# Weights of a hybrid decoder layer laid out by the host, one contiguous piece a partition

### What is the reference?

```python
h = rmsnorm(x, norm1)                                 # D_MODEL = 1024
q, k, v, z, xbc, dt_raw, g_a, g_b = split(h @ w_in)   # 512, 128, 128, 1024, 1536, 16, 1024, 1024 columns
a_out = sliding_window_attention(q, k, v, sinks)      # 8 heads of 64, 2 key/value heads, window 128
m_out = mamba2(z, xbc, dt_raw, ...)                   # causal conv, scan in chunks of 128, gate by silu(z), norm
merged = sigmoid(g_a) * (a_out @ w_oa) + sigmoid(g_b) * (m_out @ w_ob)
x = x + merged @ w_o
hm = rmsnorm(x, norm2)
x = x + square(relu(hm @ w_up)) @ w_down              # 4096 wide
y = rmsnorm(x, final_norm)                            # outputs also hold the new key/value, conv and scan states
```

### What does the change do?

The host hands over each weight already cut into the pieces that one transfer moves, with the contraction row inside a block of 128 as the partition, and with all that one partition receives side by side. Query, key, value and step columns become one tensor of 784 columns and one transfer in place of eleven, and the two transfers of a quarter of w_oa become one. All are still float32 in HBM and cast by the transfer. The tile wqkv takes the place of wq, wk and wv; the matmuls, their order, and the order of the other transfers stay. The waits for the two groups of pieces become one wait.

```diff
-    w_in = din("w_in", [D, INW])
-    w_oa = din("w_oa", [512, D])
...
+    w_qkv = din("w_qkv", [128, 8, 784])
+    w_z = din("w_z", [128, 8, 1024])
+    w_x = din("w_x", [128, 8, 1536])
+    w_ga = din("w_ga", [4, 128, 8, 256])
+    w_gb = din("w_gb", [4, 128, 8, 256])
+    w_oa = din("w_oa", [4, 128, 4, 256])
+    w_ob = din("w_ob", [4, 128, 8, 256])
+    w_o = din("w_o", [128, 8, 1024])
+    w_up = din("w_up", [8, 128, 8, 512])
+    w_down = din("w_down", [8, 128, 4, 1024])
...
-                        pe.wait_ge(wqk_in, 3, 1)
+                        pe.wait_ge(wqkv_in, "w")
...
-lhsT=wq[:, kc, g, :]
+lhsT=wqkv[:, kc, g * 128:(g + 1) * 128]
...
-                        pe.wait_ge(wv_in, "dt")
...
-                    e.dma_start(out=wk, in_=w_in[:, 512:640].rearrange("(kc p) n -> p kc n", p=128)).then_inc(*wqk_in.up("k"))
-                    wsrc = w_in[:, 0:512].rearrange("(kc p) (kv g d) -> p kc kv g d", p=128, kv=2, g=4)
-                    for g in range(4):
-                        for kv in range(2):
-                            e.dma_start(out=wq[:, :, g, kv * 64:(kv + 1) * 64], in_=wsrc[:, :, kv, g, :]).then_inc(*wqk_in.up(g, kv))
-                    e.dma_start(out=wv[:, :, 0:128], in_=w_in[:, 640:768].rearrange("(kc p) n -> p kc n", p=128)).then_inc(*wv_in.up("v"))
-                    e.dma_start(out=wv[:, :, 128:144], in_=w_in[:, 3328:3344].rearrange("(kc p) n -> p kc n", p=128)).then_inc(*wv_in.up("dt"))
+                    e.dma_start(out=wqkv, in_=w_qkv).then_inc(*wqkv_in.up("w"))
...
-                    e.dma_start(out=wz, in_=w_in[:, 768:1792].rearrange("(kc p) n -> p kc n", p=128)).then_inc(*wz_in.up("wz"))
+                    e.dma_start(out=wz, in_=w_z).then_inc(*wz_in.up("wz"))
...
+            e.dma_start(out=wga[ws], in_=w_ga[qi]).then_inc(*wc_in[ws].up("ga", qi))
+            e.dma_start(out=wgb[ws], in_=w_gb[qi]).then_inc(*wc_in[ws].up("gb", qi))
+            e.dma_start(out=woa[ws], in_=w_oa[qi]).then_inc(*wc_in[ws].up("oa", qi))
+            e.dma_start(out=wob[ws], in_=w_ob[qi]).then_inc(*wc_in[ws].up("ob", qi))
...
-                        e.dma_start(out=wup[ws], in_=w_up[:, p * 512:(p + 1) * 512].rearrange("(kc q) n -> q kc n", q=128)).then_inc(*we_in[ws].up("up", p))
-                        e.dma_start(out=wdn[ws], in_=w_down[p * 512:(p + 1) * 512, :].rearrange("(f q) n -> q f n", q=128)).then_inc(*we_in[ws].up("dn", p))
+                        e.dma_start(out=wup[ws], in_=w_up[p]).then_inc(*we_in[ws].up("up", p))
+                        e.dma_start(out=wdn[ws], in_=w_down[p]).then_inc(*we_in[ws].up("dn", p))
...
+def laid_out(g):
+    def rows(w, kc, n):
+        parts = w.shape[1] // n
+        return np.ascontiguousarray(w.reshape(kc, 128, parts, n).transpose(2, 1, 0, 3))
+    w = g("w_in")[0]
+    q = w[:, 0:512].reshape(D, 2, 4, 64).transpose(0, 2, 1, 3).reshape(D, 512)
+    qkv = np.concatenate([q, w[:, 512:768], w[:, 3328:3344]], axis=1)
...
```

More of the change, by code:

```diff
@@ L206, in phase_A @@
             xt = [A.f32(1024) for _ in range(4)]
-            wq = A.bf(8 * 512).rearrange("p (k g c) -> p k g c", k=8, g=4)
+            wqkv = A.bf(8 * 784).rearrange("p (k c) -> p k c", k=8)
             vcpad = A.bf(16 * 256).rearrange("p (s k c) -> p s k c", s=16, k=2)
@@ L217, in phase_A @@
             junk = A.bf(1024)
-            wk = A.bf(8 * 128).rearrange("p (k c) -> p k c", k=8)
-            wv = A.bf(8 * 144).rearrange("p (k c) -> p k c", k=8)
             thz = [A.bf(512) for _ in range(2)]
@@ L329, in phase_A @@
             nw_in = landed("nw1_in", ["nw"])
-            wqk_in = landed("wqk_in", ["k"] + [(g, kv) for g in range(4) for kv in range(2)])
-            wv_in = landed("wv_in", ["v", "dt"])
+            wqkv_in = landed("wqkv_in", ["w"])
             wz_in = landed("wz_in", ["wz"])
@@ L462, in qkv @@
                             for kc in range(8):
-                                i = e.matmul(bank("q", T, g)[:, 0:n], lhsT=wq[:, kc, g, :], rhs=hT[:, kc, c0:c0 + n], start=(kc == 0), stop=(kc == 7))
+                                i = e.matmul(bank("q", T, g)[:, 0:n], lhsT=wqkv[:, kc, g * 128:(g + 1) * 128], rhs=hT[:, kc, c0:c0 + n], start=(kc == 0), stop=(kc == 7))
                             i.then_inc(*filled.up("q", T, g))
@@ L466, in qkv @@
                         for kc in range(8):
-                            i = e.matmul(bank("k", T)[:, 0:n], lhsT=wk[:, kc, :], rhs=hT[:, kc, c0:c0 + n], start=(kc == 0), stop=(kc == 7))
+                            i = e.matmul(bank("k", T)[:, 0:n], lhsT=wqkv[:, kc, 512:640], rhs=hT[:, kc, c0:c0 + n], start=(kc == 0), stop=(kc == 7))
                         i.then_inc(*filled.up("k", T))
-                        pe.wait_ge(wv_in, "dt")
                         for t in tiles_of(T):
@@ L473, in qkv @@
                             for kc in range(8):
-                                i = e.matmul(bank("v", t)[0:rows, 0:144], lhsT=hT[:, kc, t * 128:t * 128 + rows], rhs=wv[:, kc, :], start=(kc == 0), stop=(kc == 7))
+                                i = e.matmul(bank("v", t)[0:rows, 0:144], lhsT=hT[:, kc, t * 128:t * 128 + rows], rhs=wqkv[:, kc, 640:784], start=(kc == 0), stop=(kc == 7))
                             i.then_inc(*filled.up("v", t))
@@ L478, in qkv @@
                                 for kc in range(8):
-                                    i = e.matmul(bank("kt", t)[0:rows, 0:128], lhsT=hT[:, kc, t * 128:t * 128 + rows], rhs=wk[:, kc, :], start=(kc == 0), stop=(kc == 7))
+                                    i = e.matmul(bank("kt", t)[0:rows, 0:128], lhsT=hT[:, kc, t * 128:t * 128 + rows], rhs=wqkv[:, kc, 512:640], start=(kc == 0), stop=(kc == 7))
                                 i.then_inc(*filled.up("kt", t))
@@ L807, in _ @@
                                     in_=cv[:, :, kv * 64:(kv + 1) * 64].rearrange("s t c -> t s c")).then_inc(*vc_in.up(kv))
-                    e.dma_start(out=wx, in_=w_in[:, 1792:3328].rearrange("(kc p) n -> p kc n", p=128)).then_inc(*wx_in.up("wx"))
+                    e.dma_start(out=wx, in_=w_x).then_inc(*wx_in.up("wx"))
                     for t in range(8, 17):
@@ L833, in build_program @@
         woa = [kview(3584 * j + 3072, 4, 256) for j in range(2)]
-        woa_src = w_oa.rearrange("(kv g d) n -> kv d g n", kv=2, g=4)
-        wc_in = [landed("wC%d_in" % j, [(w, qi) for qi in range(4) if qi % 2 == j for w in ("ga", "gb", "oa0", "oa1", "ob")]) for j in range(2)]
+        wc_in = [landed("wC%d_in" % j, [(w, qi) for qi in range(4) if qi % 2 == j for w in ("ga", "gb", "oa", "ob")]) for j in range(2)]
         def load_quarter(e, qi):
             ws = qi % 2
[L839 to L844, removed]
+            e.dma_start(out=wga[ws], in_=w_ga[qi]).then_inc(*wc_in[ws].up("ga", qi))
+            e.dma_start(out=wgb[ws], in_=w_gb[qi]).then_inc(*wc_in[ws].up("gb", qi))
+            e.dma_start(out=woa[ws], in_=w_oa[qi]).then_inc(*wc_in[ws].up("oa", qi))
+            e.dma_start(out=wob[ws], in_=w_ob[qi]).then_inc(*wc_in[ws].up("ob", qi))
         def phase_B():
@@ L2166, in _ @@
                     load_quarter(e, 1)
-                    e.dma_start(out=wo, in_=w_o.rearrange("(kc p) n -> p kc n", p=128)).then_inc(*wo_in.up("wo"))
+                    e.dma_start(out=wo, in_=w_o).then_inc(*wo_in.up("wo"))
                     for it, (dm, T) in enumerate(IT):
@@ L2240, in _get_program @@
     return _CACHE[key]
+def laid_out(g):
[5 more added lines that the diff above has]
+    qkv = np.concatenate([q, w[:, 512:768], w[:, 3328:3344]], axis=1)
+    oa = g("w_oa")[0].reshape(2, 4, 64, D).transpose(1, 0, 2, 3).reshape(512, D)
+    down = g("w_down")[0].reshape(8, 4, 128, D).transpose(0, 2, 1, 3)
+    return dict(w_qkv=rows(qkv, 8, 784)[0], w_z=rows(w[:, 768:1792], 8, 1024)[0], w_x=rows(w[:, 1792:3328], 8, 1536)[0],
+                w_ga=rows(w[:, 3344:4368], 8, 256), w_gb=rows(w[:, 4368:5392], 8, 256), w_oa=rows(oa, 4, 256), w_ob=rows(g("w_ob")[0], 8, 256),
+                w_o=rows(g("w_o")[0], 8, 1024)[0], w_up=rows(g("w_up")[0], 8, 512), w_down=np.ascontiguousarray(down))
 def make_in_maps(inp):
@@ L2260, in make_in_maps @@
     vecs = np.ascontiguousarray(np.broadcast_to(vecs[None], (128, 4, D)))
-    shared = dict(w_in=g("w_in")[0], w_oa=g("w_oa")[0], w_ob=g("w_ob")[0], w_o=g("w_o")[0], w_up=g("w_up")[0],
-                  w_down=g("w_down")[0], vecs=vecs, cstf=cf, cstb=cbb)
+    shared = dict(laid_out(g), vecs=vecs, cstf=cf, cstb=cbb)
     maps = []
```

### What does the profiler show before the change?

How to read it: one execution, slowest core, us unless ns; L and a number is a source line. 1 busy time by engine, 2 the same in 40 slices (tenths; PEclk the granted TensorE clock), 3 DMA queues, 4 the chain that set the end, 5 groups by cost and what they waited for, 6 DMA issues and landing times.

```text
span 1479.8 us, 24740 instructions; the slowest of 8 cores (1474.7 to 1479.8 us)
## 1 busy us (share of the span) xinstructions
PE 1251.1 (85%) x8044; PEld 678.1 (46%) x8044; DVE 686.8 (46%) x1102; ACT 488.9 (33%) x935; POOL 444.5 (30%) x605
## 2 busy tenths in 40 slices
PE   1756799878888888669999996679999999999995
PEld 0423354746666666334444442334444444444442
DVE  1234356358777877862222223333343443343456
ACT  3244245545555455432222222331112111111133
POOL 4211720204433343412332221123323323323242
PEclk9868789989998999869999999999999999999997
DMA  9973001201222222728404134232404214034023
GB/s 189 142 144 77 17 26 65 56 16 44 54 71 73 61 58 65 130 61 108 47 8 47 44 54 103 78 68 34 57 1 57 31 28 57 10 49 58 2 100 136
DMA packets 97618, 93.42 MB, mean 63 GB/s; under 512 B 22163, under 2 KB 78867, under 8 KB 97462
## 3 DMA queue, kind: packets, MB, share of 16 engines
q0 software_dynamic: 47952, 34.11, 18.8%
q1 hardware_dynamic: 49542, 57.73, 13.4%
HBM read 103.33 MB, written 24.43 MB: 86 GB/s over the span
## 4 chain that ended last, share of the span: by engine, by line
PE 48%; DVE 2%; issue 2%; DMA 1%; ACT 1%; POOL 0%; DVEq 0%; POOLq 0%; ACTq 0%; SPq 0%
PE bank L1980 15%; PE bank L1999 15%; PE bank L1921 4%; PE bank L1962 4%; PE bank L1936 4%; PE bank L1931 4%; PE bank L1926 2%; DVE arena L2098 1%; DMA arena<-xin 1%; PE bank L1949 1%; DVE arena L2135 1%; ACT arena L2073 0%; ACT arena L2046 0%; DVE arena L2108 0%; POOL arena L1887 0%
## 5 line engine op out<-in xcount | busy, mean ns | idle before, releaser
L2135 DVE TENSOR_TENSOR arena<-arena,bank 128x512 f32<-128x512 f32 (+1 forms) x272 | 185.5, 686 | 275.4 <-PE bank L1999 273.3
L1980 PE MATMUL bank<-arena 128*128 128x512 bf16 (+1 forms) x1280 | 237.2, 342 | 9.9 <-ACT arena L2046 9.7
L1999 PE MATMUL bank<-arena 128*128 128x512 bf16 (+1 forms) x1088 | 243.7, 382 | 0.6 <-DVE arena L2135 0.6
L2164 POOL TENSOR_TENSOR arena<-arena 128x512 bf16<-128x512 bf16 (+1 forms) x160 | 141.8, 891 | 281.0 <-ACT arena L2046 280.8
L2046 ACT ACTIVATE arena<-bank 128x512 bf16<-128x512 f32 (+1 forms) x160 | 83.2, 522 | 352.9 <-PE bank L1980 347.1
L1980 PEld LDWEIGHTS bank<-arena 128*128 128x128 bf16 x1280 | 108.9, 98 | 134.6 <-issue 14.5
L1999 PEld LDWEIGHTS bank<-arena 128*128 128x128 bf16 (+1 forms) x1088 | 107.1, 99 | 129.3 <-issue 7.4
L1208 PE MATMUL bank<-arena 128*128 128x256 bf16 x768 | 97.7, 284 | 4.2 <-PEq L401 4.2
L1208 PEld LDWEIGHTS bank<-arena 128*128 128x128 bf16 x768 | 78.5, 103 | 24.5 <-issue 9.7
L2171 POOL TENSOR_TENSOR arena<-arena 128x512 bf16<-128x512 f32 (+1 forms) x40 | 42.7, 1076 | 147.8 <-DVE arena L2088 109.6
L453 PE MATMUL bank<-arena 128*128 128x128 bf16 (+1 forms) x136 | 15.6, 287 | 67.7 <-DVE arena L671 67.7
(11 more groups left out here) (227 smaller groups left out, 1943.5 us busy)
## 6 DMA issues: line engine op xcount, KB each, us to landing
arena<-xin SPq DMA_DIRECT2D x32, 512.0 KB, 5.2
arena<-sssm SPq DMA_DIRECT2D x16, 512.0 KB, 6.6
nss<-arena SPq DMA_DIRECT2D x16, 512.0 KB, 4.7
arena<-w_up POOLq DMA_DIRECT2D x8, 1024.0 KB, 14.7
arena<-w_down POOLq DMA_DIRECT2D x8, 1024.0 KB, 18.8
yout<-arena SPq DMA_DIRECT2D x16, 512.0 KB, 2.6
gzd<-arena SPq DMA_DIRECT2D x16, 256.0 KB, 2.0
arena<-arena SPq DMA_DIRECT2D x256, 0.8 KB
```

The lines of the kernel that those rows point to most:

```text
L1980: i = e.matmul(banks[6 + f % 2][:, 0:n], lhsT=wup[p % 2][:, kc, f * 128:(f + 1) * 128], rhs=hT[:, kc, c0:c0 + n], start=(kc == 0), stop=(k ...
L1999: i = e.matmul(banks[2 + m % 4][0:rows, :], lhsT=upT[k % 2][:, f, j0:j0 + rows], rhs=wdn[p % 2][:, f, half * 512:(half + 1) * 512], start= ...
L2135: e.tensor_tensor(out=x1[0:rows, t, hs], in0=x1[0:rows, t, hs], in1=banks[2 + m % 4][0:rows, :], op=ALU.add).then_inc(*x1_add.up(p, t, half))
L2164: e.tensor_tensor(out=upT[k % 2][:, f, 0:n], in0=rl[f % 2][:, 0:n], in1=rl[f % 2][:, 0:n], op=ALU.mult).then_inc(*up_set.up(k, f))
```

### What were the times without the change?

| what | before |
|---|---|
| time, median of 3 runs | 1512.82 us (1485.36 to 1590.69) |
| profiled execution: span of the slowest core | 1479.8 us (cores 1474.7 to 1479.8) |
| mean granted TensorE clock, either die | 0.926 |
| TensorE busy with matmuls | 1251.1 us, 85% of the span |
| DVE, ACT, POOL busy | 46%, 33%, 30% |
| queue of the transfers that POOL issues (q0) | 47952 packets, 34.11 MB, 18.8% of 16 engines' span |
| queue of the transfers that SP issues (q1) | 49542 packets, 57.73 MB, 13.4% of 16 engines' span |

### What did the forecast say?

TensorE, busy 85% of the span, was taken to bound the kernel. The terms were summed to about -10 us, which from the lowest time of before, 1485.36, gave 1476 us, with a range of 1460 to 1508 us.

### Did it help?

The edit cost 0.55% of the run time.

The changed kernel takes 1.0055 times the time of before (95% interval 1.0033 to 1.0077): about 8 us were lost where 10 were to be won. The median of its six runs is 1534.43 us (1490.43 to 1677.28) against 1498.89 (1480.73 to 1590.69) over six of the kernel before; the ratio leaves out the runs in which some cores ran at a lower clock, so that it rests on two times after (1490.43 and 1491.41) and three before (1480.73 to 1485.36), and the runs left out make up the rest of the distance between the medians.

A forecast was written before the change was run, and what follows sets the result against it.

The forecast's parts named there:

- the first query block stops waiting for its weights: Start of the kernel: the 11.39 us wait for w_in before the first query block at 37.10 us would go.
- The estimate of 28 us: Start: the single 1568 KB query weight transfer, issued near 2 us, would take 26 us and land near 28 us.
- The line behind it: Line through single transfers of 3072 and 2048 KB, landed in 38.3 and 30.0 us, giving 26 us for 1568 KB.
- the first tile's scaling stands behind the constants: Start: the four tiles would not be ready sooner, though POOL is freed of ten issues.
- they would still land at 14.49 us: Start: the landing time of the constants, taken from the trace of the kernel before.
- The whole gain at the start: Query block starting between 27 and 28.5 us, so 9 to 10 us saved, in full on the path.
- The other stages' transfers: Transfers outside the start and stage D end before their readers ask, so their gain is off the path.
- a wait for a tile of x in stage D: Stage D: 12.36 us on the chain while first MLP weights come in; faster weights could give back some 3 us.
- The strongest way to the other side: Long weight pieces hold engines against 4 KB rows of x: 12 us more at three places, stages A and D; slower by over 2%: 0.08.
- The 1515 us named for it: End time of the kernel if path loads of x in stages A and D took 12 us more at three places.

### Why was the prediction wrong?

The forecast was 10 us faster, at 1476 us with a range of 1460 to 1508; measured were 0.55% more time and a median of 1534.43 us, outside the range. That the median fell outside comes from the spread of the runs: the two times from which the 0.55% comes, 1490.43 and 1491.41 us, lie inside the range, but some 15 us above the forecast and above the times of before that they are set against (1480.73 to 1485.36). The main cause of the outcome is that the long contiguous pieces of the weights held up the short rows of the other queue: near 600 us TensorE waited up to 16.4 us for the scan's state while the weights of the first quarter of the gates and branch projections came in, where it had waited at most 6.2, and at the start the constants landed some 9 us later, which took back what the faster query weights had won. On the profiled cores the waits for the scan's state grew from 6.7 to 17.1 us in all, and the span by 9.1. With only the weights of the quarters cut back to pieces of 1 KB the kernel took 1.0004 (0.9984 to 1.0024) of the time of before, from 1.0055 (1.0033 to 1.0077).

- That the first query block stops waiting for its weights was right: the 11.39 us of waiting for them are gone, and they land at 20.5 us. The estimate of 28 us was too late by 7.5 us: they land in 18.9 us and not in 26. The line behind it went through transfers in pieces of 4 and 6 KB, and this one has pieces of 25 KB; cut into pieces of 3136 bytes it took 26.3 to 29.1 us.
- That the first tile's scaling stands behind the constants was right; that they would still land at 14.49 us is the step that failed first. The number was read from a trace in which the query weights came in many small pieces, and carried over as if it were fixed. With the weights in long pieces the constants landed at 21.6 to 24.3 us. The whole gain at the start, forecast as 9 to 10 us, was gone: the query block started at 36.94 us on the profiled core, at 37.10 before. With the query columns in pieces of 3136 bytes, same issue and same bytes, the constants landed at 15.4 to 17.4 us and the query block started at 28.9 to 30.8.
- The other stages' transfers were put at nothing, because they end before their readers ask. That is true of the weights, and it is the second step that failed: nobody waited for a quarter's weights, but the load of the scan's state beside them, on which TensorE does wait, went from a longest 10.3 to 19.8 us on the profiled cores. The wait was in the trace of before already, as 6.7 us, and wasn't read.
- A faster weight load was to give back some 3 us of a wait for a tile of x in stage D. It didn't: 12.36 us became 14.16 on the profiled cores, and the wait is 10.8 to 14.2 us over all cores against 10.9 to 12.5 on six of before. The forecast's sum had also left these 3 us out: with them its terms make 12 to 13 us, not 10.
- The strongest way to the other side was named rightly as a mechanism, weight pieces of many kilobytes that hold the engines against shorter rows, with a chance of 0.08 for more than 2%. Its places were wrong (rows of x in the first stage and in the projection by w_o, where it was the constants in the first stage and the scan's state in the second), and 36 us was too much: it took back the 10 us of the start and cost some 8 more. (The 1515 us named for it adds the 36 to the span of before; from the forecast's own 1476 us they make 1512.)

The Trainium skill has a rule that bears on this in "DMA: Bandwidth & Descriptors", section "Queues, rings and completion order": an engine goes round between the queues that have work for it, and drains a whole packet of one before it switches. The runs agree in direction: shorter pieces in one queue, with issue and bytes kept, let the other queue's constants land 5 to 8 us sooner, core by core, and its own weights 8 to 10 us later (26.3 to 29.1 against 17.2 to 19.2 us). No trace shows the turns themselves: that the turn goes by exactly one piece was inferred, not measured.

What stays open: why the wait near 600 us strikes some cores and spares others, with the same order of issues and the same 1.2 us between them (in the changed kernel's execution five of eight cores waited 15 us or more, with only the query columns in short pieces three); and how much the query columns and the quarter, both in short pieces, gain over the kernel before: 0.9962 has an interval from 0.9910 to 1.0014, and without one time of before that stands apart (1499.78 us; the other six are 1480.42 to 1485.43) the ratio of the means is 0.9979.

### What carries over to other kernels?

A weight that is prefetched in time gains nothing from a faster transfer; what the faster transfer can change is when the loads beside it land. Before making pieces longer, list the transfers of the other queues that are in flight at the same time and whose reader is waiting, and price those. Where such a one exists, keep the pieces of the prefetch about as short as its rows (here 3136 bytes beside rows of 3 to 4 KB, and 1 KB beside rows of 512 bytes), or issue it behind the load that is on the path, and see which load stands next in line: with the query columns issued behind the constants, a tile of x came late on four cores and the query block started at 37.5 to 39.4 us there.

### What did the runs show of the hardware that was not expected?

- What the transfer gained by long pieces the other queue lost in large part. Over the cores, query weights of 1568 KB landed in 17.2 to 19.2 us in pieces of 25088 bytes and in 26.3 to 29.1 us in pieces of 3136; the 392 KB of constants issued 1.4 us later took 18.6 to 21.3 and 12.4 to 14.3 us.
- The same program on eight cores showed the collision near 600 us on some cores only, with waits of 2.2 to 16.4 us in one execution.
- Fewer packets freed engine time and shortened the weights' transfers, and did not make the kernel faster: the weight queue went from 47952 to 11376 packets and from 18.8% to 15.3% of the engines' span, and the w_up transfer of an MLP pass from 14.7 to 10.0 us to landing, while the kernel became slower.
